# Expert tables stored so that a load of V reads one run for each partition

## The edit

The tables are laid out anew, on the host and in `uvb`. Before, the row of an expert held 1024 values of U and then 1024 of V. Now each block of 256 rows (one cast DMA) holds first the two tiles of U that belong to it, and then a quarter of one load of V: 32 partitions, for each 16 slices times 512 columns in a row. The casts, their number and size, and the waits on them are the same.

```diff
-    uvb_p = uvb_d.rearrange("(i p) d -> i p d", p=128)
+    uvb_x = uvb_d.rearrange("(n p) d -> n (p d)", p=256)
+    uvb_u = uvb_x[:, 0:256 * D].rearrange("n (r p d) -> n r p d", r=2, p=128)
+    uvb_w = uvb_x[:, 256 * D:512 * D].rearrange("(s h q) (p x) -> s h q p x", h=2, q=4, p=32)
...
-                e.dma_start(out=UT[i % NU][:], in_=uvb_p[i % 128, :, 0:D]).then_inc(ld_u[i % NU], 16)
+                e.dma_start(out=UT[i % NU][:], in_=uvb_u[(i % 128) // 2, i % 2]).then_inc(ld_u[i % NU], 16)
...
-                e.dma_start(out=VT[w % NV][:], in_=uvb_p[16 * s:16 * s + 16, :, D + hf * 512:D + hf * 512 + 512].rearrange(
-                    "i p d -> p i d")).then_inc(ld_v[w % NV], 16)
+                e.dma_start(out=VT[w % NV][:].rearrange("p i d -> p (i d)"), in_=uvb_w[s, hf]).then_inc(ld_v[w % NV], 16)
...
-    uv = np.empty((128, 128, 2 * D), f32)
-    uv[:, :, :D] = u4.transpose(1, 3, 2, 0).reshape(128, 128, D)
-    uv[:, :, D:] = v4.transpose(1, 0, 2)
+    uv = np.empty((64, 2, 256 * D), f32)
+    uv[:, 0] = u4.transpose(1, 3, 2, 0).reshape(64, 256 * D)
+    uv[:, 1] = v4.transpose(1, 0, 2).reshape(8, 16, 128, 2, 512).transpose(0, 3, 2, 1, 4).reshape(64, 256 * D)
```

## The computation

```python
def peer(x, wq, subkeys, u_tab, v_tab):
    ...
    eidx = jnp.take_along_axis(cand_i, pos, axis=-1)
    gates = jax.nn.softmax(top_s, axis=-1)
    ...
    def block(args):
        xb, ib, gb = args
        ue = u_tab[ib]
        hcur = jnp.einsum('thkd,td->thk', ue, xb, preferred_element_type=f32)
        a = gb * jax.nn.gelu(hcur, approximate=False)
        ve = v_tab[ib]
        return jnp.einsum('thk,thkd->td', a, ve.astype(f32)).astype(x.dtype)

def reference(x, ...):
    h = x
    for l in range(DEPTH):
        ...
        h = h + jnp.matmul(mixed, w_out[l])
        h = h + peer(rms_norm(h, norm2_g[l]), peer_wq[l], peer_subkeys[l], peer_u[l], peer_v[l])
    return rms_norm(h, final_g)
```

## Baseline

| | us |
|---|---|
| median of 3 runs | 3096.32 |
| lowest, highest | 3088.47, 3117.86 |
| the profiled execution, its time | 3118.3 |
| its span on the slowest core (core 7) | 3116.5 |
| TensorE matmuls busy | 2489.4 |
| GpSimd busy | 1250.7 |
| VectorE busy | 1640.9 |
| ScalarE busy | 904.5 |

### Its profile

One profiled execution on the slowest core, in us unless ns is written; L12 is line 12 of the kernel. 1 busy time (PEld: TensorE's weight loads), 2 busy tenths in 40 slices (PEclk: granted clock), 3 DMA queues, 4 the chain that ended last, 5 costly groups with the idle time before them and its releaser, 6 DMA issues.

```text
span 3116.5 us, 47527 instructions; the slowest of 8 cores (3060.0 to 3116.5 us)
## 1 busy us (share of the span) xinstructions
PE 2489.4 (80%) x13701; PEld 1221.8 (39%) x13701; DVE 1640.9 (53%) x4757; ACT 904.5 (29%) x1696; POOL 1250.7 (40%) x1169
## 2 busy tenths in 40 slices
PE   3675766666411368998999899999899999999998
PEld 2432333333201234444444444444444444444443
DVE  2355776666432578766717777645776630110011
ACT  3332323222111343333323333332333332211111
POOL 3442345334130016455543664563635633333332
PEclk9897888888655569999999999999999999999999
DMA  9666897968999655756767666667785676766662
GB/s 224 182 86 128 158 144 144 149 106 144 155 199 131 148 182 179 251 182 197 233 212 238 208 218 212 203 214 222 233 248 198 184 232 208 219 191 198 198 197 84
DMA packets 386137, 579.80 MB, mean 186 GB/s; under 512 B 18144, under 2 KB 286176, under 8 KB 371424
## 3 DMA queue, kind: packets, MB, share of 16 engines
q1 hardware_dynamic: 378352, 504.86, 51.4%
q0 software_dynamic: 7536, 71.91, 19.4%
HBM read 543.75 MB, written 171.97 MB: 230 GB/s over the span
## 4 chain that ended last, share of the span: by engine, by line
PE 53%; DMA 18%; POOL 9%; DVE 7%; issue 7%; SPq 3%; ACT 2%; another core or an unknown queue 1%; DVEq 0%; POOLq 0%; ACTq 0%
PE pb L504 23%; PE pb L521 22%; DMA scs<-SCS 5%; DMA SC<-scs 4%; POOL DW L697 3%; PE pr L1239 3%; DMA gates<-GST 3%; PE pb L484 3%; DMA UT<-uvb 3%; POOL DW L680 1%; SPq L349 1%; DMA XT<-xs 1%; DMA STAGE<-w_in 1%; POOL DW L687 1%
## 5 line engine op out<-in xcount | busy, mean ns | idle before, releaser
L457 POOL TENSOR_TENSOR AT<-AT,GT 128x512 bf16<-128x512 bf16 x512 | 661.9, 1295 | 1169.1 <-ACT AT L561 1001.9
L504 PE MATMUL pb<-XNP,UT 128*128 128x512 bf16 x4096 | 986.9, 385 | 33.7 <-DMA UT<-uvb 33.4
L521 PE MATMUL pb<-VT,AT 128*128 128x512 bf16 x4096 | 971.0, 381 | 17.7 <-POOL AT L457 17.7
L615 DVE TENSOR_TENSOR ACC<-pb,ACC 128x512 f32<-128x512 f32 x256 | 176.3, 689 | 823.5 <-PE pb L521 788.7
L521 PEld LDWEIGHTS pb<-VT,AT 128*128 128x128 bf16 x4096 | 402.8, 98 | 509.5 <-issue 32.2
L504 PEld LDWEIGHTS pb<-XNP,UT 128*128 128x128 bf16 x4096 | 389.5, 98 | 453.7 <-issue 58.9
L561 ACT ACTIVATE AT<-pb 128x512 bf16<-128x512 f32 x512 | 305.6, 597 | 889.3 <-PE pb L504 888.8
L546 ACT ACTIVATE GST<-pb 128x512 bf16<-128x512 f32 x512 | 293.1, 596 | 637.9 <-PE pb L484 514.0
L484 PE MATMUL pb<-OH 128*128 128x128 bf16 x2048 | 209.8, 240 | 220.8 <-ACT GST L546 143.6
L597 DVE TENSOR_TENSOR OH<-IOT,IDXT 128x2048 bf16<-128x2048 bf16 x128 | 170.5, 1332 | 232.4 <-ACT IDXT L539 107.0
L484 PEld LDWEIGHTS pb<-OH 128*128 128x128 bf16 x2048 | 160.9, 105 | 318.2 <-issue 238.5
(11 more groups left out here) (169 smaller groups left out, 2079.7 us busy)
## 6 DMA issues: line engine op xcount, KB each, us to landing
UT<-uvb SPq DMA_DIRECT2D x512, 256.0 KB, 4.3
VT<-uvb SPq DMA_DIRECT2D x64, 2048.0 KB, 12.1
uvb<-uv POOLq DMA_DIRECT2D x64, 1024.0 KB, 28.6
gates<-GST SPq DMA_DIRECT2D x64, 1024.0 KB, 6.7
GT<-gates SPq DMA_DIRECT2D x64, 1024.0 KB, 7.1
XT<-xs SPq DMA_DIRECT2D x32, 512.0 KB, 5.2
scs<-SCS SPq DMA_DIRECT2D x16, 1024.0 KB, 9.3
SC<-scs SPq DMA_DIRECT2D x16, 1024.0 KB, 10.6
```

The lines of the kernel that those rows point to most:

```text
L457: g.tensor_tensor(out=a_v, in0=a_v, in1=GT[gg % NG][:, 0:n // 32, (i % 8) * 32:(i % 8) * 32 + 32], op=ALU.mult).then_inc(a_ok, 1)
L504: mm = t.matmul(HB[i % 2][:, 0:n], lhsT=UT[i % NU][:, kc * 128:(kc + 1) * 128], rhs=XNP[p % 2][:, 0:PASSES[p], kc * 128:(kc + 1) * 128], s ...
L521: mm = t.matmul(VB[out_n % 3][:], lhsT=AT[sv % 2][:, x, blk * 128:(blk + 1) * 128], rhs=VT[w % NV][:, x, :], start=(x == 0), stop=(x == 15))
L615: v.tensor_tensor(out=dst, in0=VB[n % 3][:], in1=dst, op=ALU.add).then_inc(v_add, 1)
```

## Forecast, written ahead of the run

TensorE was taken to set the pace in the expert stage, with loads of V delaying U. 15 us from stalls plus 15 us at the passage made 30 us off 3096.32 us: 3066 us, range 3035 to 3100 us.

## Timing with the edit

Run time went up by 58.2%.

The changed kernel took 4904.72 us (median of 4 runs, 4899.03 to 4946.77) against 3107.09 us for the kernel before in the same comparison (3088.47 to 3120.64). The ratio is 1.5821, with a 95% interval of 1.5688 to 1.5954: the change made the kernel slower by 58%, far outside the predicted range. In the profiled execution all eight cores take about as long, 4837.5 to 4897.2 us, so no single core or die explains it.

The account below looks back on a forecast made before the run.

Parts of the forecast that it names:

- What bounds the stage, and who delays U: Expert stage: TensorE sets the pace; loads of V delay loads of U, costing 20.4 us of waits from 1150 us on.
- That a load of V gets faster: Expert stage: with 128 runs of 16 KB instead of 2,048 of 1 KB, 2 MB take clearly less than 12.1 us.
- 15 us from the stalls behind V: Expert stage after 1150 us: three quarters of TensorE's 20.4 us of waits for U go, about 15 us.
- 15 us from the passage between the stages: Attention to experts: half of 36.3 us of V traffic goes, taking about 15 us off the 83 us chain.
- Issuing a load of V was to shrink: Queue of SyncE: issuing a load of V, which held it 5.89 us, shrinks to about a load of U's time.
- Its strongest way to a slower kernel: Expert stage: long runs hold each of 64 U loads back half a microsecond more, 3128 us; over 1% slower had 0.07.

Follow-up runs that it names:

- run 48: Not a follow-up run: the words say that in the kernel before, a 1 KB run of a load of V took 48 ns in the mean.

## Looking back

### Why the prediction was wrong

**What bounds the stage, and who delays U.** The prediction said that TensorE sets the pace in the expert stage and that a load of V delays the load of U issued behind it. The pattern was right; it is the very one that grew. A stall behind V cost TensorE 5.0 us at most before and 32.1 us at most after.

**That a load of V gets faster: the step that failed.** The prediction counted runs, 128 of 16 KB in place of 2,048 of 1 KB, and concluded that the 2 MB "should take clearly less" than 12.1 us. It never asked over how many DMA engines those runs are spread, and a load of V got slower, not faster. The new source is 4 quarters of 32 rows with tiles of U between them, and 4 engines carried it instead of 16: a load took 36.7 us from its first run to its last, and 7.2 us before. That is the main cause of the 58%: with its 16 engines given back, by four DMAs, only a tenth of the loss was left. It is shown by the completions (12 fewer for each of 64 loads, 4 in place of 16), by 4 runs in flight at a time, and by the kernels that changed the spread. With 8 groups in place of 4 the kernel took 3977.81 us; with the same addresses and runs issued as four DMAs over 16 engines each, 3288.49 us; with one DMA from an even source (128 rows, 32 KB apart, runs of 16 KB), 3105.89 us against 3108.86 us. With the runs 32 KB apart as in that last kernel, but the groups kept from merging, it was 4973.78 us again.

**That short runs cost something here.** The prediction took 15 us from the stalls behind V and 15 us from the passage between the stages. With the even source, which keeps the spread of the kernel before, runs of 16 KB gave a ratio of 0.9992 (0.9962 to 1.0021). V landed in 11.3 instead of 12.1 us, TensorE waited 16.7 instead of 20.4 us for U after 1150 us, and the two stores of gates on the chain in the passage took 37.92 and 44.22 us against 36.46 and 46.55 us. So of 15 us from the stalls 3.7 us came, of 15 us at the passage nothing that rises over the noise. The sums took all 12.1 us to landing for something that fewer runs shorten. In the trace of the kernel before, the 2,048 runs of 1 KB of a load took 7.2 us from the start of the first to the end of the last (median of the 61 loads that stand apart in the records), a run 48 ns in the mean; with runs of 16 KB on 16 engines it was 6.5 us. So there was 0.7 us to win for each load, and both lie inside the 9 us or so that the tiles of U loaded ahead hide. Issuing a load of V was to shrink to what a load of U takes, 0.32 us in the median. It took 2.17 us before, 1.51 us in the changed kernel and 1.96 us with the even source: this missed, too.

**What the prediction left out.** Its strongest way to a slower kernel was that long runs occupy the engines in blocks, at 3128 us. Long runs on 16 engines in one even DMA cost nothing (ratio 0.9992), so this wasn't it. It also had no term for TensorE's clock. Behind each stall, 1615.4 us in 63 of them or some 25 us each, the first eight matmuls took 3.57 instead of 1.73 us, and the expert matmuls took 191.4 us more busy time in all, of 1780.7 us that the span grew; 1582.0 us of it are the longer wait for U.

**A second part, which multiplies the first.** Each run was slower too when a load or a piece of it was not spread over the 128 partitions at once: 1065 to 1269 ns, where one even DMA had 656 ns. With the engines restored by four DMAs, but not the time of a run, 180 us of the loss stayed (3288.49 against 3108.86 us). On 4 engines the same slowness weighs more, for there 32 runs follow one another. At 656 ns they would be 21 us, which is what a load took with 8 groups (21.1 us, at 3977.81 us). So an estimate from these numbers gives some 870 us of the loss of 1798 us to 4 engines at the full rate of a run, and the rest to slower runs on only 4 engines. That the slowness is neither the distance of exactly 1 MB between the quarters nor whether runs lie end to end was shown (a run of 1070 ns with padding, of 1078 ns with runs 32 KB apart; 695 ns end to end on 16 engines). What it is stays open: these kernels changed where the runs are read, and which partitions of the tile are written at the same time was never changed by itself.

### What to carry to other kernels

Before counting the runs of a transfer, look at the outermost dimension of its source, after evenly spaced dimensions are merged: a small one there can leave most DMA engines idle (4 of 16 carried the load here), and a layout that cuts a tensor into 4 blocks with something else between them makes one. The check is quick, for the number of 4-byte completions falls, the page shows no landing time, and an engine waits for DMAs while their busy share falls. And compare a transfer with the time that the loads ahead of it hide, some 9 us here: under that, making it faster brought next to nothing, over that, each microsecond was paid at each load.

### What the runs showed of the hardware that was not expected

- A DMA engine's rate for runs of 16 KB was not fixed. Where one DMA covered 128 evenly spaced partitions, 16,384 B took 656 ns, which is 25 GB/s; in the changed kernel they took 1065 ns, 15 GB/s, with only 4 runs in flight. Fewer engines did not get more each.
- Writing the source of the even layout as 4 x 32 or 8 x 16 rows had no effect: 386,137 packets either way, and 3093.45 and 3101.72 us. In the changed kernel, 4 x 32 rows with something between the groups cost 58%.
- With the spread kept, runs of 1 KB and of 16 KB were worth the same to this kernel: 3108.86 and 3105.89 us. The 2 MB passed in 7.2 us with the short runs and in 6.5 us with the long ones.
- A stall of some 25 us costs more than itself: the clock was granted at half speed for the first eight matmuls behind it, 3.57 us against 1.73 us.
